# Eight transposing loads issued in two batches instead of one per unit, and a ScalarE re-layout of x at twice the rate

**Trace summary.** One profiled execution on the slowest core, in us unless ns is written; L12 is line 12 of the kernel. 1 busy time (PEld: TensorE's weight loads), 2 busy tenths in 40 slices (PEclk: granted clock), 3 DMA queues, 4 the chain that ended last, 5 costly groups with the idle time before them and its releaser, 6 DMA issues.

```text
span 1381.9 us, 18918 instructions
## 1 busy us (share of the span) xinstructions
PE 1368.3 (99%) x6517; PEld 1131.1 (82%) x6517; DVE 1036.6 (75%) x2042; ACT 751.1 (54%) x1445; POOL 204.7 (15%) x203
## 2 busy tenths in 40 slices
PE   9998999999999999999999999999999999999998
PEld 7787878888888888788888888888888888888887
DVE  6986487888788888866568877778695968777764
ACT  6653346766676666621235655555464646555464
POOL 5132200101010010000220030212212030302100
PEclk9999999999999999999999999999999999999999
DMA  7776442221222121588222184755638192846553
GB/s 239 251 237 189 138 114 58 65 61 44 71 61 68 54 66 54 164 210 197 84 92 90 41 152 92 132 105 93 129 85 159 51 168 57 153 91 125 105 168 122
DMA packets 179932, 160.12 MB, mean 116 GB/s; under 512 B 29459, under 2 KB 141895, under 8 KB 179840
## 3 DMA queue, kind: packets, MB, share of 16 engines
q1 hardware_dynamic: 161408, 121.20, 30.2%
q0 software_dynamic: 16128, 29.37, 14.4%
q10 hardware_dynamic: 2304, 8.39, 1.8%
HBM read 94.43 MB, written 60.29 MB: 112 GB/s over the span
## 4 chain that ended last, share of the span: by engine, by line
PE 95%; DVE 2%; ACT 1%; issue 1%; DMA 1%; SPq 0%; POOL 0%; ACTq 0%; POOLq 0%; DVEq 0%
PE psU L2298 5%; PE psU L2300 5%; PE psU L2299 5%; PE psX L2568 5%; PE psU L2734 4%; PE psU L2736 4%; PE psU L2735 4%; PE psX L2298 4%; PE psX L2299 4%; PE psX L2300 4%; PE psU L2771 4%; PE psU L2773 4%; PE psU L2772 4%; PE psX L2734 3%; PE psX L2736 3%; PE psX L2735 3%
## 5 line engine op out<-in xcount | busy, mean ns | idle before, releaser
L1038 POOL DMA_DIRECT2D residual_scratch<-csum x112 | 98.4, 916 | 481.9 <-DVE csum L2182 419.3
L2005 DVE TENSOR_TENSOR ring_lo<-raw,ring_hi 128x512 fp32r<-128x512 f32 x150 | 103.2, 688 | 65.0 <-ACT ring_hi L1360 64.9
L1360 ACT ACTIVATE ring_hi<-raw 128x512 fp32r<-128x512 f32 x150 | 92.6, 624 | 64.0 <-PE psU L2773 23.3
L1251 ACT ACTIVATE pth<-psX 128x512 fp32r<-128x512 f32 x148 | 88.1, 595 | 71.4 <-PE psX L2568 70.8
L1913 DVE TENSOR_TENSOR ptl<-psX,pth 128x512 fp32r<-128x512 f32 x132 | 90.5, 689 | 25.4 <-ACT pth L1251 23.8
L1243 ACT ACTIVATE prob<-prob,nb 128x640 f32<-128x640 f32 (+7 forms) x128 | 93.4, 730 | 25.4 <-DVE nb L1887 25.2
L2298 PE MATMUL psX<-ahi,whi 128*128 128x512 f32 x256 | 103.3, 403 | 0.1
L2299 PE MATMUL psX<-alo,whi 128*128 128x512 f32 x256 | 100.9, 394 | 0.0
L2300 PE MATMUL psX<-ahi,wlo 128*128 128x512 f32 x256 | 100.5, 393 | 0.0
L2568 PE MATMUL psX<-ident,prob 128*128 128x128 f32 x592 | 89.5, 274 | 0.3 <-DVE ptl L1913 0.2
L2568 PEld LDWEIGHTS psX<-ident,prob 128*128 128x128 f32 x592 | 69.7, 140 | 16.3 <-DVE ptl L1913 3.0
(11 more groups left out here) (372 smaller groups left out, 4033.0 us busy)
## 6 DMA issues: line engine op xcount, KB each, us to landing
raw<-in_w_ff_dram SPq DMA_DIRECT2D x120, 256.0 KB, 4.3
residual_scratch<-csum POOLq DMA_DIRECT2D x112, 256.0 KB, 5.8
wraw<-in_w_in_dram SPq DMA_DIRECT2D x21, 512.0 KB, 4.2
gate_scratch<-zst SPq DMA_DIRECT2D x32, 256.0 KB, 2.9
mg<-gate_scratch SPq DMA_DIRECT2D x16, 512.0 KB, 4.3
proj_scratch<-stage SPq DMA_DIRECT2D x30, 256.0 KB, 2.2
duo_w<-in_w_in_dram SPq DMA_DIRECT2D x20, 256.0 KB, 6.7
xt<-in_x_dram SPq DMA_DIRECT2D x8, 512.0 KB, 7.1
```

The source lines that it names most:

```text
L1038: pool.dma_start(resid[rows, cols], sums[b][e][:], accum_op=ALU.add).then_inc(added[b][e], 16)
L1360: nc.scalar.activation(weights_of(g)[0], raw_of(g), ACT.Copy).then_inc(w_hi, 1)
L2005: nc.vector.tensor_tensor(lo, raw_of(g), hi.bitcast(f32), ALU.subtract).then_inc(w_lo, 1)
```

**Timings so far.**

- median of 3 runs: 1385.33 us (1383.92 to 1385.56)
- the profiled execution: its time, its span: 1383.92 us, 1381.9 us
- PE busy: 1368.3 us (99%)
- DVE, ACT, POOL busy: 1036.6 (75%), 751.1 (54%), 204.7 us (15%)
- chain of waits that ended last: PE 95%, DVE 2%, ACT 1%, issue 1%, DMA 1%
- granted TensorE clock: 9 tenths or more in all 40 slices
- gate load `mg`, issue to landing: 4.3 us (median of 16)
- load of `x_whole`, issue to landing: 4.9 us (median of 8)
- longest single wait of PE named in its waits: 2.7 us

**Reference program.**

```python
def reference(x, norm1_g, w_in, ..., w_attn_proj, w_pool, pool_scale, w_pool_proj, w_out, norm2_g, w_ff1, w_ff2, final_g):
    h = rmsnorm(x, norm1_g[l])
    proj = h @ w_in[l]                       # q, three k/v pairs, gates, pool channels, merge gates
    merge = jax.nn.sigmoid(proj[..., o_merge:]).reshape(B, S, 2, D_MODEL)
    a = nsa_attention(...) @ w_attn_proj[l]
    b = pool_mixer(u_pool, w_pool[l], pool_scale[l]) @ w_pool_proj[l]
    x = x + (merge[..., 0, :] * a + merge[..., 1, :] * b) @ w_out[l]
    h = rmsnorm(x, norm2_g[l])
    x = x + jnp.square(jax.nn.relu(h @ w_ff1[l])) @ w_ff2[l]
    return rmsnorm(x, final_g)
```

**Patch.** On SyncE, `turn_x` leaves `load_gates`. Four transposing loads are issued behind `load_ab(N3 + 2, ...)` as soon as `yo_lo` is 4, ahead of the weights of the fourth mixers unit and the gates of the second; the other four are issued behind the gates of the second, ahead of the weights of the fifth unit and the gates of the third. The rest of the stage's loads become a hardware loop of two units a turn.

On ScalarE, the copies of the operand S1 come ahead of `part_x(2, ...)`, and tiles 4 to 7 of x are copied during the first eight block products of the duos (one half tile at each) instead of during the first fifteen (two half tiles in every four).

```diff
--- before.py
+++ after.py
@@ -805,15 +805,13 @@
                     store_z(it + 1, 0)
             zscr_m = zscr.rearrange("(m z p) t -> m p z t", z=2, p=P)
 
-            def load_gates(m):
+            def load_gates(m, peeled):
 
                 for h in range(2):
-                    if m:
+                    if not peeled:
                         sp.wait_ge(ab_read, 2 * m + h - 1)
                     sp.dma_start(mg[:, h], zscr_m[bass.ds(m, 1), :, :, h * HALF:(h + 1) * HALF]
                                  .rearrange("a p z t -> p (a z) t")).then_inc(mg_in[h], 16)
-                    if m and h == 0:
-                        turn_x(m - 1)
 
             sp.wait_ge(st_o[0], 16 * (NIT // 2))
             sp.wait_ge(st_o[1], 16 * (NIT // 2 - 1))
@@ -821,23 +819,27 @@
             store_o(NIT - 1)
             sp.wait_ge(st_o[1], 16 * (NIT // 2))
             load_o(1, 0, P, o_in[2])
-            load_gates(0)
+            load_gates(0, True)
             for h in range(2):
                 store_z(2 * KT - 1, h)
             load_ab(N3 + 2, N3 % 2, 2)
+            sp.wait_ge(yo_lo, 4)
+            for k in range(KT // 2):
+                turn_x(k)
             load_ab(N3 + 3, (N3 + 1) % 2, 3)
-            sp.wait_ge(yo_lo, 4)
-            load_gates(1)
-            for m in range(2, KT - 2):
-                load_ab(N3 + m + 2, (N3 + m) % 2, m + 2)
-                load_gates(m)
-            turn_x(KT - 1)
+            load_gates(1, False)
+            for k in range(KT // 2, KT):
+                turn_x(k)
+            with sp.Fori(1, KT // 2 - 1) as j:
+                for u in range(2):
+                    load_ab(N3 + u + 2 + 2 * j, (N3 + u) % 2, 2 * j + u + 2)
+                    load_gates(2 * j + u, False)
             load_parts(N4, N4 % 2, w_out_u[:, 0:4, 0:P], w_out_u[:, 4:8, 0:P])
-            load_gates(KT - 2)
+            load_gates(KT - 2, False)
             load(N4 + 1, w_out_u[:, :, P:2 * P], (N4 + 1) % 2)
             for h in range(2):
                 sp.wait_ge(st_z[h], 16 * 2 * KT)
-            load_gates(KT - 1)
+            load_gates(KT - 1, False)
             def store_res(m):
 
                 for h in range(2):
@@ -1187,12 +1189,11 @@
             part_x(1, 0)
             part_x(1, 1)
             split_hi(3, 1, raw_need(3))
-            for j in range(HK):
-                token_hi("S2", j)
+            for name in ("S2", "S1"):
+                for j in range(HK):
+                    token_hi(name, j)
             part_x(2, 0)
             part_x(2, 1)
-            for j in range(HK):
-                token_hi("S1", j)
             take(2)
             block_hi(0)
             block_hi(1)
@@ -1211,8 +1212,8 @@
                         copy_duo(q, i)
                     if g + RING < N_PROD * len(DUOS):
                         block_hi(g + RING)
-                    if g < 2 * TT and g % 4 in (1, 2):
-                        part_x(TT // 2 + g // 4, g % 4 - 1)
+                    if g < TT:
+                        part_x(TT // 2 + g // 2, g % 2)
                     if q in (3, 4) and i == I_B21:
                         late_half_of(q - 3)
                         gelu_tanh_of(q - 3)
```

**Outcome.** The edit cost 1.1% of the run time.

The kernel after takes 1398.74 us (median of 5, 1396.69 to 1401.97) against 1384.52 us for the kernel before beside it (median of 5): slower by a ratio of 1.0107, 95% interval 1.0092 to 1.0124, or 14.2 us. The profiled execution after has a span of 1394.4 us, 12.5 us more than before.

The account below looks back on a forecast made before the run. TensorE is busy for 99% of the span, so only starving it or ending its waits counts. Mixers losses of 6.7 and 8.4 us sum to +15 us, the duo stage cancels: 1400 us, range 1392 to 1408.

Parts of the forecast that it names:

- the two terms: Mixers stage: 15 us lost to late gates; duo stage: about 3 us loss against 2.7 us gain, taken as cancelling.
- a transpose holds SyncE for 4.35 us in a batch too: Mixers stage: each transposing load holds SyncE for the median 4.35 us, so loads behind four of them wait.
- 6.7 us were forecast at the third unit: Mixers stage: the second unit's gates arrive near 601.2 us, so TensorE begins the third unit 6.7 us late.
- 8.4 us at the fourth: Mixers stage: the third unit's gates free the bank at 621.9 us, TensorE wants it at 613.5: 8.4 us lost.
- the duo stage cancels: Duo stage: ScalarE's waits for x tiles may cost 3 us; x's earlier last store may remove TensorE's 2.7 us wait.
- the ring of four weight blocks: Duo stage: waits and work for three x tiles use up the lead of ScalarE's ring, costing perhaps 3 us.
- The strongest rival: Mixers stage: transposes behind another take about 2 us, both batches fit, duo wait gone; about 1382.5 us; faster given 0.06.

**Why the total was right and the two terms were not.**

The forecast was 1400 us from a baseline of 1385.3: 15 us slower, all of it in the mixers stage, with a loss and a gain in the duo stage that cancel. The kernel is 14.2 us slower. The direction and the mechanism of the mixers stage held; the split did not. Two errors of opposite sign met: 15.1 us were forecast for the mixers stage and 7.1 measured, 0.3 us for the duo stage and 5.3 measured. The traced losses add up to 12.4 us, and that the medians came within 1 us of the forecast is luck.

**Main cause.** SyncE issues its loads in program order, and a transposing load holds it for microseconds. With four in a row ahead of the gates of the second and of the third mixers unit, those gates are issued at 597.9 and 613.1 us of the span, and TensorE cannot reuse a PSUM bank until VectorE has them. SyncE's part of the change alone made the kernel 8.9 us slower (1393.01 against 1384.10 us). With the same two batches but gates issued from ScalarE's queue and the next weights ahead of each batch it took 1384.41 us against 1384.07: nothing is lost when nothing that is soon needed stands behind the transposes. The second cause is ScalarE's. Copying x at twice the rate through a single buffer makes it stand in order until the next tile has landed, and a PSUM copy that TensorE needs stands behind it. That part alone cost 4.9 us (1388.97 us), and the doubled rate alone 5.3 us; with a second buffer for the tile of x that part made the kernel 4.0 us faster than before (1380.07 against 1384.10 us).

**The step that was mis-sized: a transpose holds SyncE for 4.35 us in a batch too.** The forecast multiplied the median of the kernel before by four, 17.4 us a batch. The batches took 13.05 and 12.47 us. The chain of waits of the kernel after shows the second one singly:

```profile
598.94 5.53 SPq L784
...
604.51 2.18 SPq L784
...
606.72 2.19 SPq L784
...
608.95 2.46 SPq L784
```

The first, behind other loads, takes 5.53 us, those behind another transpose 2.2 to 2.5 us; in the first batch the four took 5.01, 3.49, 2.03 and 2.38 us. The median of before was measured where each stood behind gate and weight loads, and it is the price of that place. The 9.3 us that the two batches were shorter than assumed cover the difference of 8.0 us between the 15.1 us that were forecast for the stage and the 7.1 us that it lost; against them stands, for one, that the second unit's gates took 5.4 us to land where 4.3 us were assumed. Wait by wait, 6.7 us were forecast at the third unit and 3.6 were measured, 8.4 us at the fourth and 0.4 were measured, besides the 2.7 us at low clock between them. Each wait was forecast at the right unit; its size hangs on the difference of two large numbers, so an error of a third in one term (17.4 us for about 12.8) more than doubled the forecast of the stage.

**The step that was missing, and did not matter for the sum: the clock.** Behind the 3.6 us wait the granted clock was 0.50 until about 610 us, and 13 matmuls started 0.43 us apart instead of 0.23: 2.7 us. Behind the 3.9 us gap in the duo stage it did the same, another 2.7 us. Behind the gaps of 2.0 and 0.4 us it did not fall, nor behind the kernel before's gap of 2.9 us at 116 us. Both times a later wait, whose end does not hang on TensorE, absorbed it. In the duo stage the chain of waits from 61 to 95 us holds no matmul; in the mixers stage, with SyncE's part alone, the low clock lasted for 6 starts only and the wait for the third unit's gates grew from 0.23 to 1.70 us. The mixers stage's loss is fixed by when those gates land. The Trainium skill, "TensorE: Matmul & The Clock Gate", section "Wait — 56ns, not 53.3ns?", gives 426.7 ns from start to start for 512 columns at the lower level and 215.7 ns at the upper one; the trace agrees with the first (427 ns) and shows 227 ns for the second.

**The step that failed: the duo stage cancels.** The forecast was 3 us of loss, from ScalarE waiting for each tile of x, and 2.7 us of gain, from the last store of x landing earlier and no longer holding up SyncE's weight loads. A gain was there, and larger: between 110 and 130 us TensorE had missed 3.5 us, and the run with two buffers came out 4.0 us faster. The loss was 8.7 us. It was sized by the ring of four weight blocks, as if only the blocks stood behind the late tile of x, and these have a lead. The copy of a PSUM bank has none: in the kernel after, the tile lands at 77.39 us, `stage` is copied at 78.37, and TensorE, whose last matmul started at 74.97, goes on at 79.14. Of all that stands behind a wait, the item with the least lead sets the price.

**The strongest rival**, a transpose of about 2 us when behind another so that both batches fit the slack, was nearer to the traces than the sum was: 2.0 to 2.5 us for five of the six, 3.5 us for the other. It failed because the first of a batch takes 5.0 to 5.5 us, so that a batch held SyncE for about 12.8 us and not for 8, and because the duo stage lost.

That the DMA engines' traffic is the reason was the other reading to exclude, and the windows view made it plausible, with a DMA share of about 1 in the stretch. Beside the transposes loads did land later: with the gates on ScalarE's queue and the next weights ahead of each batch, the six gate loads issued beside the transposes took 4.3 to 10.2 us to land, against 3.3 to 5.2 us for the same six in the kernel before. VectorE stood 4.14 us for one of them and TensorE for none, and the kernel took the time of before. So with the order mended all of the traffic costs no time; how much of the 5.4 us that the second unit's gates took in the kernel after is traffic was not tried. The Trainium skill, "DMA: Bandwidth & Descriptors", section "Queues, rings and completion order", states that SyncE and ScalarE each own a row of rings and that a DMA engine takes turns between rows. No run here shows these turns themselves.

**What to carry to other kernels.**

Price a load that is moved ahead of others by what is then issued behind it and by the lead that each of these has, not by its own lateness; the item with the least lead decides. A queue's hold time taken from a trace belongs to the place where it was measured, so a batch of equal loads is to be priced as one first and several followers. When work on a shared in-order engine is to be hurried, first look whether its load can be issued one buffer earlier.

**What the runs showed of the hardware that was not expected.**

Four transposing loads of one column block each held SyncE for 12.5 to 13.1 us when only SyncE's queue was in use, but for 15.3 to 18.7 us when ScalarE's queue carried the gate loads meanwhile; the transposes' issue to landing grew from a median of 4.7 to 7.9 and 8.6 us. Why the second queue lengthens the hold was not tried. After waits of TensorE of nearly the same length the clock stayed low for different times: 13 starts after 3.6 us in the kernel after and after 3.8 us with the gates on ScalarE's queue, 6 starts after 3.5 us with SyncE's part alone. ScalarE's part alone spread more from run to run (1388.24 to 1390.73 us) than the two-buffer kernel (1379.87 to 1380.35 us).
